# Scaling the sub-layer outputs by the post-norm root: from VectorE to GpSimd at the eight norm borders

## The chip, the cores and the metric

One core of a Trainium2 chip runs the whole program. The metric is the device time of one execution in microseconds (us). Its five engines run their own instruction queues and meet only through semaphores: TensorE (PE, with PEld for the loading of its stationary operand), VectorE (DVE), ScalarE (ACT), GpSimd (POOL) and SyncE (SP), which issues most of the transfers.

## The reference

Two layers of a streaming encoder, for 512 prompt rows and 64 sample rows at once. Each layer has four sub-layers (a SwiGLU feed-forward, a token mixer, cross-attention into 256 memory tokens, a second feed-forward). Around each of them stand two norms:

```python
def rmsnorm(x, g):
    xf = x.astype(jnp.float32)
    y = xf * lax.rsqrt(jnp.mean(xf * xf, axis=-1, keepdims=True) + EPS)
    return (y * g.astype(jnp.float32)).astype(x.dtype)

for l in range(DEPTH):
    h = rmsnorm(x, norm_pre[l, 0])
    x = x + 0.5 * rmsnorm(swiglu(h, ffn1_gu[l], ffn1_down[l]), norm_post[l, 0])
    h = rmsnorm(x, norm_pre[l, 1])
    ...
    x = x + rmsnorm(mix, norm_post[l, 1])
    h = rmsnorm(x, norm_pre[l, 2])
    x = x + rmsnorm(memory_attention(h, mem_k[l], mem_v[l], w_mq[l], w_mo[l]), norm_post[l, 2])
    h = rmsnorm(x, norm_pre[l, 3])
    x = x + 0.5 * rmsnorm(swiglu(h, ffn2_gu[l], ffn2_down[l]), norm_post[l, 3])
```

All of it is float32. The end of one sub-layer and the start of the next, where the post-norm, the residual addition and the next pre-norm meet, is called a border here.

## The kernel before

**Layout.** The residual `x`, the sub-layer's output `y` and the inputs of the products are kept feature-major: 8 tiles of 128 features (`KD = 8`, index k) by 576 rows (`T`), and each tile is worked on in two halves of 288 columns (`HALF`, index h). The products are made to float32's precision from pairs: `h_hi` and `h_lo` (a rounded value and what is left of it) and `w_hi` and `w_lo` for the weights, three matmuls of 128x128 by 288 for each pair of tiles. ScalarE makes the high parts and VectorE the low ones (`split` and `upcoming` for the weights, L1199; `pre_piece`, L860, and `low_piece`, L1207, for h). `h_lo` lies in the same memory as `y`: the low part of a tile takes the place of the output tile that is no longer needed.

**Borders.** There are eight, numbered pn = 0 to 7, four per layer: D1 and D2 end the feed-forwards, OUT the mixer, MO the cross-attention. TensorE's `close` computes the last output tile half by half; the mean squares are summed with matmuls against a matrix of ones (`post_sum`). For each half, ScalarE starts the root by Ln and Exp (`post_root`, L884 and L885), and VectorE mends it in one Newton step of three instructions (`newton`, L1213 to L1215), which leaves 1/rms in `rinv`. Then `update` goes through the 8 tiles of the half: `scaled` multiplies `y` by `rinv` (L1238), one tile ahead of the residual's step `x += weight * y` (L1247), and behind that comes the low part of the tile before (L1207). ScalarE waits for each `x` half-tile, makes `h_hi` and the square for the next pre-norm from it (L860, L863); TensorE sums the squares (`pre_sum`, L363) and in `opening` (L333) starts the next sub-layer's first two units, tile by tile: for each h and k it waits for that `h_hi` and that `h_lo`.

**What sets the order.** Each engine's order is written out by hand. Between the tiles of `update` stand other steps of VectorE at fixed places (the dictionary `beside`): the copy-out of the last tile's second half (`last_y`, L1232, which reads PSUM), the low parts of the next weights (`upcoming`), the Newton steps of the second half's post-norm (`post_root(pn, 1)`) and of the next pre-norm (`pre_root`). At OUT TensorE doesn't open the next sub-layer directly: it runs 8 memory units (L320) and puts two sums of squares behind each.

**GpSimd** does two things in the program before: at each border it adds the squares of tiles 1 to 6 into `acc` (`add_squares`, L1657, 128x576, six per border), and between the borders it issues loads and stores of caches and outputs.

Of the kernel before, what the change touches and what calls it, by code (L numbers as in the profile page):

```python
# [9 lines left out]
ALU = mybir.AluOpType  # L10
# [6 lines left out]
KD = D // P  # L17
# [62 lines left out]

NW = 3
HALF = [slice(0, HT), slice(HT, T)]

def hybrid_trunk(nc, i, o):
    ctx = ExitStack()
    with ctx:
# [103 lines left out]
        def sem(name):  # L190
            return ctx.enter_context(nc.semaphore(name))
# [11 lines left out]
        qsq_r, qsq_d, qye_r, rs_r = (sem(n) for n in ("pre_square_ready", "pre_square_summed", "pre_root_estimated", "pre_root_ready"))  # L203
        half_d, half_e = sem("last_tile_half_done"), sem("last_tile_half_emptied")
        x_r, hi_r, lo_r = sem("x_ready"), sem("h_hi_ready"), sem("h_lo_ready")
        y_r = sem("y_scaled")
        xt_d = sem("x_transposed")
        par_d, par_r = sem("gains_transposed"), sem("gains_ready")
        sg_r, pr_r, ahi_r, alo_r = (sem(n) for n in ("silu_ready", "inner_ready", "a_hi_ready", "a_lo_ready"))
# [973 lines left out]
        def _(v):  # L1183
# [3 lines left out]
            def link(ins):  # L1187

                chain[0] += 1
                ins.then_inc(dch, 1)  # L1190
                v.wait_ge(dch, chain[0])
# [29 lines left out]

            def post_root(pn, h):
                v.wait_ge(pye_r, 2 * pn + h + 1)
                link(newton(PX[1], h))

            def y_tile(pn, m):
                v.wait_ge(psq_r, (KD - 1) * pn + m + 1)
# [7 lines left out]
            def update(pn, weight, beside):  # L1235

                def scaled(h, k):
                    TT(y[:, k, HALF[h]], y[:, k, HALF[h]], rinv[:, HALF[h]], ALU.mult).then_inc(y_r, 1)  # L1238

                last = pn == 4 * DEPTH - 1  # L1240
                for h in range(2):
                    scaled(h, 0)
                    for k in range(KD):
                        if k + 1 < KD:
                            scaled(h, k + 1)
                        v.wait_ge(y_r, 2 * KD * pn + KD * h + k + 1)
                        STT(x[:, k, HALF[h]], y[:, k, HALF[h]], weight, x[:, k, HALF[h]], ALU.mult, ALU.add).then_inc(x_r, 1)  # L1247
                        if k and not last:
                            low_piece(pn + 1, h, k - 1)
                        if KD * h + k in beside:  # L1250
                            beside[KD * h + k]()
                    if not last:
                        low_piece(pn + 1, h, KD - 1)
# [396 lines left out]
        def _(pool):  # L1650
            def add_squares(pn):

                for m in range(1, KD - 1):
                    pool.wait_ge(psq_r, (KD - 1) * pn + m + 1)
                    if m > 1:
                        pool.wait_ge(acc_r, (KD - 2) * pn + m - 1)
                    nc.gpsimd.tensor_tensor(acc[:, :], acc[:, :], sq[:, m % 2, :], ALU.add).then_inc(acc_r, 1)  # L1657

            dma = pool.dma_start
            dma(lst[:, :, :], i["lm"].rearrange("n p m -> p n m")).then_inc(lm_l, 16)  # L1660
            for l in range(DEPTH):
                add_squares(4 * l)

                pool.wait_ge(tile_e, tile_base(l, "IN"))
                for c in range(2):
# [35 lines left out]
                dma(mtok[:, :, :], i["mem_prompt"][0].rearrange("(b p) d -> p b d", p=P)).then_inc(mem_l, 16)  # L1701
                dma(mv_s[:, :, :], i["cache_mem_v"][l, 0].rearrange("(b p) h d -> p b (h d)", p=P)).then_inc(cv_l, 16)
                add_squares(4 * l + 1)
                pool.wait_ge(mt_d, 4 * (l + 1))
                dma(mtok[:, :, :], i["cache_mem_k"][l, 0].rearrange("(b p) h d -> p b (h d)", p=P)).then_inc(ck_l, 16)
                pool.wait_ge(kr_e, 8 * (l + 1))
                dma(o["mem_v"][l, 0].rearrange("(b p) h d -> p b (h d)", p=P), mv_p[:, :, :]).then_inc(y_s, 16)
                dma(o["mem_k"][l, 0].rearrange("(b p) h d -> p b (h d)", p=P), mtok[:, :, :]).then_inc(kr_s, 16)
                add_squares(4 * l + 2)
                add_squares(4 * l + 3)  # L1710
            for b in range(NXA):
                pool.wait_ge(yt_e, b + 1)
                dma(o["y_p"][0][b * P:(b + 1) * P, :] if b < NCH else o["y_s"][0], xtok[0:rows(b), b, :]).then_inc(y_s, 16)
# [46 lines left out]
```

## Time and profile before

| | us |
|---|---|
| median of 3 runs | 2952.39 |
| lowest, highest | 2950.47, 2952.81 |
| the profiled execution, whole | 2951.26 |
| its span, first to last instruction | 2948.7 |

| engine | busy us in the span | share |
|---|---|---|
| TensorE, matmul | 2825.7 | 96% |
| TensorE, weight load | 2706.4 | 92% |
| VectorE | 1343.1 | 46% |
| ScalarE | 942.1 | 32% |
| GpSimd | 106.3 | 4% |

In the rows below, times stand in us from the span's start. A row of a timeline is an instruction: its start, its length, engine, line and operation, what it writes and reads (128x288 is a half-tile), how many alike are merged in it, and in brackets how long the engine had been idle before it and what ended that. Instructions of one engine overlap by a little: two half-tile instructions of VectorE that are recorded as 0.45 us each start 0.37 us apart. Busy time of TensorE is not time at its full rate; PEclk is the share of the full clock (2.4 GHz) that was granted, 0.50 is 1.2 GHz.

### The profile page before, as it was taken

The numbers are of one execution on the slowest core, as the hardware profiler recorded it, in microseconds if no ns is written. First come the engines' busy times: TensorE is split into PE (matmuls) and PEld (weight loads), VectorE is DVE, ScalarE is ACT, GpSimd is POOL, SyncE is SP. The second block draws the span as 40 slices with busy tenths as digits, with TensorE's granted clock in tenths as the row PEclk, the third lists the DMA queues.
The fourth block names the chain that finished last, engine by engine and source line by source line (L and its number), as shares of the span: only waits on it lengthen the run. The fifth ranks groups of instructions, "written<-read, shape, count | busy, mean of one in ns | idle before, by whom it ended". The sixth has DMA issues, their size and how long they took to land.

```text
span 2948.7 us, 47340 instructions
## 1 busy us (share of the span) xinstructions
PE 2825.7 (96%) x20946; PEld 2706.4 (92%) x20946; DVE 1343.1 (46%) x1803; ACT 942.1 (32%) x1347; POOL 106.3 (4%) x122
## 2 busy tenths in 40 slices
PE   8999999997998999999999999999979989999997
PEld 7999999995897899999999999999858968999997
DVE  5444225746553364442354442366556435444423
ACT  4222214325443242222232222242254334322221
POOL 0000000001100100000000000000001001000000
PEclk9999999997999999999999999999989999999999
DMA  3222322222332122232222232222223311222321
GB/s 110 85 78 85 89 76 66 65 76 45 108 115 79 58 58 85 78 90 80 80 66 85 79 92 81 72 72 58 74 69 108 108 50 58 86 79 85 91 80 62
DMA packets 420865, 233.03 MB, mean 79 GB/s; under 512 B 7092, under 2 KB 415704, under 8 KB 420728
## 3 DMA queue, kind: packets, MB, share of 16 engines
q1 hardware_dynamic: 414544, 210.33, 24.5%
q0 software_dynamic: 5952, 20.59, 2.4%
q8 instruction: 110, 1.80, 0.3%
q14 instruction: 27, 0.22, 0.0%
q10 hardware_dynamic: 232, 0.08, 0.0%
HBM read 219.44 MB, written 11.54 MB: 78 GB/s over the span
## 4 chain that ended last, share of the span: by engine, by line
PE 86%; DVE 7%; ACT 4%; DMA 2%; issue 1%; POOL 0%; ACTq 0%; DVEq 0%; POOLq 0%
PE PS L346 72%; PE PS L333 3%; PE PS L320 2%; PE PS L811 1%; PE PS L760 1%; DVE y L1238 1%; PE PS L500 1%; DVE w_lo L1199 1%; PE PS L363 1%; DVE x L1247 1%; DVE at_w L1529 1%; DMA out_dram<-proj 1%; ACT w_hi L851 1%; DVE h_lo L1207 1%; PE PS L608 1%
## 5 line engine op out<-in xcount | busy, mean ns | idle before, releaser
L1199 DVE TENSOR_TENSOR w_lo<-raw,w_hi 128x1024 fp32r<-128x1024 f32 (+1 forms) x372 | 490.5, 1319 | 904.0 <-ACT w_hi L851 902.4
L346 PE MATMUL PS<-h_hi,w_hi 128*128 128x288 f32 x3712 | 799.2, 297 | 2.0 <-ACT mvT L1131 1.0
L346 PE MATMUL PS<-h_hi,w_lo 128*128 128x288 f32 x3712 | 794.6, 296 | 0.0
L346 PE MATMUL PS<-h_lo,w_hi 128*128 128x288 f32 x3712 | 794.4, 296 | 0.0
L851 ACT ACTIVATE w_hi<-raw 128x1024 fp32r<-128x1024 f32 (+1 forms) x372 | 414.5, 1114 | 886.5 <-DMA raw<-in_ffn_down_dram 315.1
L346 PEld LDWEIGHTS PS<-h_hi,w_hi 128*128 128x128 f32 x3712 | 597.4, 189 | 5.2 <-issue 1.4
L346 PEld LDWEIGHTS PS<-h_lo,w_hi 128*128 128x128 f32 x3712 | 598.1, 189 | 0.0
L346 PEld LDWEIGHTS PS<-h_hi,w_lo 128*128 128x128 f32 x3712 | 598.1, 189 | 0.0
L346 PE MATMUL PS<-a_hi,w_hi 128*128 128x288 f32 x1232 | 263.9, 296 | 0.0
L346 PE MATMUL PS<-a_lo,w_hi 128*128 128x288 f32 x1232 | 263.8, 296 | 0.0
L346 PE MATMUL PS<-a_hi,w_lo 128*128 128x288 f32 x1232 | 263.7, 296 | 0.0
L346 PEld LDWEIGHTS PS<-a_hi,w_lo 128*128 128x128 f32 x1232 | 198.6, 189 | 0.0
L346 PEld LDWEIGHTS PS<-a_hi,w_hi 128*128 128x128 f32 x1232 | 198.6, 189 | 0.0
L346 PEld LDWEIGHTS PS<-a_lo,w_hi 128*128 128x128 f32 x1232 | 198.6, 189 | 0.0
L920 ACT ACTIVATE a_hi<-ut 128x576 f32 (+1 forms) x88 | 60.5, 687 | 283.8 <-DVE ut L1269 283.8
L1657 POOL TENSOR_TENSOR acc<-acc,sq 128x576 f32<-128x576 f32 x48 | 69.6, 1449 | 1932.8 <-ACT sq L877 1932.8
L916 ACT ACTIVATE sg<-gt 128x576 f32<-128x576 f32 x88 | 60.4, 686 | 199.6 <-DVE gt L1263 199.6
L1228 DVE TENSOR_SCALAR y<-PS,par 128x576 f32<-128x576 f32 x56 | 45.8, 818 | 158.6 <-ACT sq L877 134.8
L1453 DVE SCALAR_TENSOR_TENSOR proj<-PS,rinv 128x576 f32<-128x576 f32 x52 | 39.3, 758 | 162.2 <-PE PS L346 162.0
L1272 DVE TENSOR_TENSOR a_lo<-ut,a_hi 128x576 f32 (+1 forms) x88 | 66.7, 758 | 83.8 <-ACT a_hi L920 83.8
L860 ACT ACTIVATE h_hi<-x,par 128x288 fp32r<-128x288 f32 x128 | 67.8, 530 | 76.2 <-DVE x L1247 68.0
L363 PE MATMUL PS<-sqp,cst 128*128 128x288 f32 x256 | 87.4, 436 | 4.6 <-ACT sqp L863 4.6
(298 smaller groups left out, 3335.7 us busy)
## 6 DMA issues: line engine op xcount, KB each, us to landing
raw<-in_ffn_gu_dram SPq DMA_DIRECT2D x176, 512.0 KB, 3.8
raw<-in_ffn_down_dram SPq DMA_DIRECT2D x64, 704.0 KB, 4.3
raw<-in_w_in_dram SPq DMA_DIRECT2D x52, 512.0 KB, 3.8
raw<-in_w_out_dram SPq DMA_DIRECT2D x16, 512.0 KB, 3.6
raw<-in_w_mk_dram SPq DMA_DIRECT2D x16, 512.0 KB, 3.5
raw<-in_w_mv_dram SPq DMA_DIRECT2D x16, 512.0 KB, 3.5
raw<-in_w_mq_dram SPq DMA_DIRECT2D x16, 512.0 KB, 3.6
raw<-in_w_mo_dram SPq DMA_DIRECT2D x16, 512.0 KB, 3.6
```

The source lines that it names most:

```text
L320: m = mm(out, lhs(a, k), rhs(b, k), start=(first and n == 0), stop=(last and n == 3 * kt - 1))
L333: m = mm(PL[slot][:, h, 0:HT], wt(ws)(a, k), (hi, lo)[b][:, k0 + k, HALF[h]], start=(first and n == 0), stop=(last and n == 2))
L346: m = mm(PL[slot][:, h, 0:HT], wt(ws)(a, k), (hi, lo)[b][:, k0 + k, HALF[h]], start=(first and n == 0), stop=(last and n == 3 * kt - 1))
L363: mm(PX[0][:, h, 0:HT], ones, sqp[:, piece(pn, h, k) % 4, :], start=(k == 0), stop=(k == KD - 1)).then_inc(qsq_d, 1)
L851: A(whi(c % NW, slice(0, words)), rawu(c % NW, slice(0, words)), ACT.Copy).then_inc(whi_r, 1)
L860: A(h_hi[:, k, HALF[h]], x[:, k, HALF[h]], ACT.Copy, scale=gpre(l, n, k)).then_inc(hi_r, 1)
L916: A(sg[:, :], gt[:, :], ACT.Silu).then_inc(sg_r, 1)
L920: A(a_hi[:, at, :], ut[:, :].rearrange("p (o t) -> p o t", o=1), ACT.Copy).then_inc(ahi_r, 1)
L1199: TT(wlo(c % NW, w_), rawu(c % NW, w_), f32(whi(c % NW, w_)), ALU.subtract).then_inc(wlo_r, 1)
L1228: TS(halves(y[:, m, :]), PL[m % 2][:, :, 0:HT], gpost(pn // 4, pn % 4, m), None, ALU.mult).then_inc(tile_e, 1)
L1272: TT(a_lo[:, at, :], ut[:, :].rearrange(o1, o=1), f32(a_hi[:, at, :]), ALU.subtract).then_inc(alo_r, 1)
L1657: nc.gpsimd.tensor_tensor(acc[:, :], acc[:, :], sq[:, m % 2, :], ALU.add).then_inc(acc_r, 1)
```

## The change

GpSimd gets a new step, `scale`, that multiplies the half-tiles of `y` by `rinv`, behind its `add_squares` of the same border. VectorE keeps that product for the first two half-tiles of the first half (`OWN_Y = 2`) and leaves the other 14 of each border's 16 to GpSimd. VectorE's residual step waits for GpSimd's tile (`yp_r`) where it waited for its own (`y_r`). The last Newton instruction of a post-norm root now signals `prv_r`, for which VectorE and GpSimd both wait. The instructions of TensorE, ScalarE and the SyncE queue stay as they were. GpSimd's loads and stores of a border stay behind its work on that border, and so now stand behind `scale`.

```diff
+OWN_Y = 2
...
             def post_root(pn, h):
                 v.wait_ge(pye_r, 2 * pn + h + 1)
-                link(newton(PX[1], h))
+                newton(PX[1], h).then_inc(prv_r, 1)
+                v.wait_ge(prv_r, 2 * pn + h + 1)
...
                 for h in range(2):
-                    scaled(h, 0)
                     for k in range(KD):
-                        if k + 1 < KD:
-                            scaled(h, k + 1)
-                        v.wait_ge(y_r, 2 * KD * pn + KD * h + k + 1)
+
+                        if h == 0 and k == 0:
+                            for own in range(OWN_Y):
+                                scaled(0, own)
+                        if h == 0 and k < OWN_Y:
+                            v.wait_ge(y_r, OWN_Y * pn + k + 1)
+                        else:
+                            v.wait_ge(yp_r, (2 * KD - OWN_Y) * pn + KD * h + k - OWN_Y + 1)
                         STT(x[:, k, HALF[h]], y[:, k, HALF[h]], weight, x[:, k, HALF[h]], ALU.mult, ALU.add).then_inc(x_r, 1)
...
+            def scale(pn):
+
+                for h in range(2):
+                    pool.wait_ge(prv_r, 2 * pn + h + 1)
+                    for k in range(OWN_Y if h == 0 else 0, KD):
+                        nc.gpsimd.tensor_tensor(y[:, k, HALF[h]], y[:, k, HALF[h]], rinv[:, HALF[h]], ALU.mult).then_inc(yp_r, 1)
...
                 add_squares(4 * l + 2)
+                scale(4 * l + 2)
                 add_squares(4 * l + 3)
+                scale(4 * l + 3)
```

The order of VectorE's instructions at the first border (D1 of layer 0), from the first half's last Newton instruction on. Before:

```order
L1215 SCALAR_TENSOR_TENSOR rinv<-gt,rinv 128x288 [waits vector_step]
L1238 TENSOR_TENSOR y<-y,rinv 128x288 [waits vector_step]
L1238 TENSOR_TENSOR y<-y,rinv 128x288
L1247 SCALAR_TENSOR_TENSOR x<-y,x 128x288 [waits y_scaled]
L1238 TENSOR_TENSOR y<-y,rinv 128x288
L1247 SCALAR_TENSOR_TENSOR x<-y,x 128x288 [waits y_scaled]
L1207 SCALAR_TENSOR_TENSOR h_lo<-x,par,h_hi 128x288 [waits h_hi_ready]
L1238 TENSOR_TENSOR y<-y,rinv 128x288
L1247 SCALAR_TENSOR_TENSOR x<-y,x 128x288 [waits y_scaled]
L1207 SCALAR_TENSOR_TENSOR h_lo<-x,par,h_hi 128x288 [waits h_hi_ready]
```

The same place after (in the changed file the Newton step is L1217, the product L1241, the residual L1254, the low part L1209):

```order
L1217 SCALAR_TENSOR_TENSOR rinv<-gt,rinv 128x288 [waits vector_step]
L1241 TENSOR_TENSOR y<-y,rinv 128x288 [waits post_root_ready]
L1241 TENSOR_TENSOR y<-y,rinv 128x288
L1254 SCALAR_TENSOR_TENSOR x<-y,x 128x288 [waits y_scaled] x2
L1209 SCALAR_TENSOR_TENSOR h_lo<-x,par,h_hi 128x288 [waits h_hi_ready]
L1254 SCALAR_TENSOR_TENSOR x<-y,x 128x288 [waits y_scaled_by_pool]
L1209 SCALAR_TENSOR_TENSOR h_lo<-x,par,h_hi 128x288 [waits h_hi_ready]
L1254 SCALAR_TENSOR_TENSOR x<-y,x 128x288 [waits y_scaled_by_pool]
```

From the third tile on VectorE has two instructions per tile where it had three, and a wait for GpSimd ahead of each residual step.

GpSimd's order from the squares of the first border on, after (before, the DMA row with its wait stood right behind the row with x5):

```order
L1664 TENSOR_TENSOR acc<-acc,sq 128x576 [waits post_squares_added,post_square_ready] x5
L1671 TENSOR_TENSOR y<-y,rinv 128x288 [waits post_root_ready]
L1671 TENSOR_TENSOR y<-y,rinv 128x288 x5
L1671 TENSOR_TENSOR y<-y,rinv 128x288 [waits post_root_ready]
L1671 TENSOR_TENSOR y<-y,rinv 128x288 x7
L1682 DMA small<-in_state_conv_dram 128x2x1 [waits psum_tile_emptied]
```

Six products of the first half and eight of the second are new there, each group behind one wait for the root and with none between its tiles.

## Rows read from the trace of the kernel before

**Rows 1.** The page, busy time, share and instructions of each engine over the span:
```profile
PE 2825.7 (96%) x20946; PEld 2706.4 (92%) x20946; DVE 1343.1 (46%) x1803; ACT 942.1 (32%) x1347; POOL 106.3 (4%) x122
```
**Rows 2.** Timeline of TensorE at border D1 of layer 0, its idle times:
```profile
460.12 0.40 PE L333 MATMUL PS<-h_lo,w_hi 128*128 128x288 f32 x1 [0.52 <-DVE h_lo L1207]
...
466.53 0.41 PE L333 MATMUL PS<-h_lo,w_hi 128*128 128x288 f32 x1 [0.33 <-DVE h_lo L1207]
...
470.38 0.41 PE L333 MATMUL PS<-h_lo,w_hi 128*128 128x288 f32 x1 [1.47 <-DVE h_lo L1207]
```
**Rows 3.** Timeline of VectorE at the same border, one tile and the next's start:
```profile
449.88 0.45 DVE L1238 TENSOR_TENSOR y<-y,rinv 128x288 f32<-128x288 f32 x1
450.25 0.45 DVE L1247 SCALAR_TENSOR_TENSOR x<-y,x 128x288 f32<-128x288 f32 x1
450.62 0.52 DVE L1207 SCALAR_TENSOR_TENSOR h_lo<-x,par,h_hi 128x288 fp32r<-128x288 f32 x1
451.05 0.45 DVE L1238 TENSOR_TENSOR y<-y,rinv 128x288 f32<-128x288 f32 x1
```
**Rows 4.** Stretches at D1, MO, OUT: length, PE, PEld, DVE, ACT, POOL busy, PEclk, DMA:
```profile
447.60:473.00 25.40, 23.05 (x139) 20.02 (x137) 24.47 (x57) 17.05 (x39) 2.19 (x3) 1.00 0.16 45
1029.40:1056.20 26.80, 22.02 (x102) 17.76 (x100) 24.62 (x57) 17.00 (x38) 0.00 (x0) 0.81 0.07 20
805.50:840.40 34.90, 32.61 (x222) 27.85 (x222) 31.57 (x63) 24.25 (x52) 0.00 (x0) 1.00 0.40 121
```
**Rows 5.** Timeline of TensorE at MO, two pairs of tiles that follow each other:
```profile
1038.41 1.16 PE L363 MATMUL PS<-sqp,cst 128*128 128x288 f32 x2
...
1040.09 1.16 PE L363 MATMUL PS<-sqp,cst 128*128 128x288 f32 x2
...
1044.40 0.65 PE L363 MATMUL PS<-sqp,cst 128*128 128x288 f32 x2
...
1045.28 0.65 PE L363 MATMUL PS<-sqp,cst 128*128 128x288 f32 x2
```
**Rows 6.** Waits of TensorE at MO of layer 0 (1018 to 1062): us, times, longest:
```profile
PE PS L333 <- DVE h_lo L1207: 2.5, 3, 1.2
PE PS L333 <- ACT h_hi L860: 2.2, 2, 2.0
```
**Rows 7.** Waits of TensorE at OUT of layer 0 (784 to 846):
```profile
PE PS L363 <- ACT sqp L863: 2.3, 4, 1.0
```
**Rows 8.** Timeline of all engines beside GpSimd's last sum in layer 0's OUT:
```profile
797.96 1.43 POOL L1657 TENSOR_TENSOR acc<-acc,sq 128x576 f32<-128x576 f32 x1 [4.97 <-ACT sq L877]
797.99 0.82 DVE L1228 TENSOR_SCALAR y<-PS,par 128x576 f32<-128x576 f32 x1 [3.92 <-ACT sq L877]
798.86 1.61 DVE L1199 TENSOR_TENSOR w_lo<-raw,w_hi 128x1024 fp32r<-128x1024 f32 x1
```
**Rows 9.** Timeline of GpSimd, a fill of one element:
```profile
668.66 0.09 POOL L1681 MEMSET reset_a<- 128x1 f32 x1
```
**Rows 10.** Timeline of all engines beside GpSimd's first sum in layer 0's OUT:
```profile
762.32 1.23 DVE L1199 TENSOR_TENSOR w_lo<-raw,w_hi 128x1024 fp32r<-128x1024 f32 x1
...
762.92 1.91 POOL L1657 TENSOR_TENSOR acc<-acc,sq 128x576 f32<-128x576 f32 x1 [11.28 <-ACT sq L877]
```
**Rows 11.** Timeline of VectorE at the last border (D2 of layer 1):
```profile
2922.47 0.52 DVE L1232 TENSOR_SCALAR y<-PS,par 128x288 f32<-128x288 f32 x1 [5.20 <-ACT sq L880]
...
2927.20 0.46 DVE L1215 SCALAR_TENSOR_TENSOR rinv<-gt,rinv 128x288 f32<-128x288 f32 x1
...
2935.45 0.82 DVE L1247 SCALAR_TENSOR_TENSOR x<-y,x 128x288 f32<-128x288 f32 x2
```
**Rows 12.** The tile `mtok`, its reader after the load L1705: ns, first and last start:
```profile
L783 PE MATMUL PS<-cst,mtok x32: 272/273/328, 925.7 to 2377.3; 128*128 128x128 f32 x32
```
**Rows 13.** Stretches at D1 and MO of layer 0, columns as in rows 4:
```profile
466.00:471.00 5.00, 3.18 (x16) 2.12 (x14) 4.71 (x12) 3.45 (x7) 0.00 (x0) 1.00 0.01 3
...
1029.00:1036.00 7.00, 3.58 (x11) 2.09 (x12) 6.21 (x14) 4.27 (x9) 0.00 (x0) 0.81 0.27 78
...
1039.00:1042.00 3.00, 3.00 (x11) 2.57 (x10) 3.00 (x9) 2.40 (x7) 0.00 (x0) 0.50 0.00 0
```

More of the change, by code:

```diff
@@ L205, in hybrid_trunk @@
         x_r, hi_r, lo_r = sem("x_ready"), sem("h_hi_ready"), sem("h_lo_ready")
-        y_r = sem("y_scaled")
+        y_r, yp_r, prv_r = sem("y_scaled"), sem("y_scaled_by_pool"), sem("post_root_ready")
         xt_d = sem("x_transposed")
@@ L1662, in _ @@
                 add_squares(4 * l)
+                scale(4 * l)
                 pool.wait_ge(tile_e, tile_base(l, "IN"))
@@ L1703, in _ @@
                 add_squares(4 * l + 1)
+                scale(4 * l + 1)
                 pool.wait_ge(mt_d, 4 * (l + 1))
```

## Prediction

> **What bounds the kernel now.** The engines' busy times come first: TensorE is at 96%, VectorE at 46%, GpSimd at 4% [rows 1]. A share of VectorE's work is worth something only where TensorE waits for it, and those places are the eight borders. At D1 of layer 0 the timeline of TensorE shows idle times of 0.52, 0.33 and 1.47 us, all ended by an `h_lo` of VectorE [rows 2]; D2 of layer 0 and D1 of layer 1 repeat them. VectorE's own timeline says why: a tile costs it 451.05 - 449.88 = 1.17 us, 0.37 for `y`, 0.37 for `x` and 0.43 for `h_lo` from start to start [rows 3], and from the root at 447.6 to the last `h_lo` it is busy 24.5 of 25.4 us [rows 4]. TensorE needs 1045.28 - 1044.40 = 0.88 us per tile of three products and two sums at full clock [rows 5]. At these borders VectorE sets the pace. At MO TensorE waits 2.5 us for `h_lo` and 2.2 us for `h_hi` [rows 6]; at OUT 2.3 us for squares [rows 7]. At the last border VectorE alone stands between the last product and the output.
>
> **What is taken out.** 14 products of 0.37 us per border, 5.2 us of VectorE. Two stay, so that the first two tiles need no word from GpSimd. If that were all, a tile would cost VectorE 0.80 us, less than TensorE's 0.88, and the waits for `h_lo` would go.
>
> **What is added.** 14 products on GpSimd. Its 128x576 addition takes 1.43 us [rows 8]. No row shows a half-tile of it. Halving gives 0.72 us; with the 0.09 us of a one-element fill as fixed part [rows 9] it is (1.43 - 0.09) / 2 + 0.09 = 0.76. Left alone, GpSimd would keep up with VectorE's 0.80. It isn't left alone. In two places of the trace it meets a VectorE instruction that reads two operands from SBUF. At 762.92 it starts while a `w_lo` runs until 763.55, and takes 1.91 us [rows 10] instead of 1.43: 0.48 more, as though it had started at 763.40, 0.15 before the `w_lo`'s recorded end. At 798.86 a `w_lo` starts while GpSimd's addition runs until 799.39, and takes 1.61 us [rows 8] instead of 1.23 [rows 10]: 0.38 more, again as though it had started 0.15 before the other's end. The copy of `y` from PSUM just ahead lay wholly beside GpSimd and ended before it [rows 8], so it wasn't held back. Where VectorE reads two SBUF operands, the two engines **take turns, instruction by instruction**, and nothing is won by their running side by side. `x` (from y and x), `h_lo` (from x and h_hi), `w_lo` and the last two instructions of a Newton step are all of this kind.
>
> The Trainium skill, page "SBUF — State Buffer", section "Who interferes with whom", has this as a rule: a VectorE instruction with two SBUF inputs and a GpSimd instruction that reads SBUF exclude each other, and the later one blocks until the first is done. The trace agrees, by its 0.48 and 0.38 us. By the rule, `scalar_tensor_tensor` is held like `w_lo`, which no row shows; that gives the sum below, and without it the time would be that of the rival "no turns".
>
> **The sum at one border.** A GpSimd product holds VectorE off for its length less the 0.15: 0.72 - 0.15 = 0.57, up to 0.76 if nothing is saved. I take 0.65: both meetings showed the 0.15 saved, but a product's fixed part may well be more than a fill's. 14 of them are 9.1 us (8.0 to 10.6) in place of 5.2. Against that stands what they can lie beside: the `last_y` copy (0.43) and the first instruction of two Newton steps (2 x 0.47), which read PSUM, 1.4 us in all, and VectorE's idle time in the stretch [rows 4].
> - **D1, D2** (3 borders inside the program): 0.9 us idle, of which I let GpSimd use 0.4, since it mostly has no product left or no root yet. 9.1 - 5.2 - 1.4 - 0.4 = +2.1 (ends 8.0 - 5.2 - 1.4 - 0.9 = +0.5 and 10.6 - 5.2 - 1.4 = +4.0). After TensorE's last wait, for tile 4 of the second half [rows 2], it has only 0.88 us per tile of its own, so it passes this on nearly whole.
> - **MO** (2): 2.2 us idle, 1.1 used: +1.4 (-0.8 to +4.0). TensorE runs at half clock in the middle, which hides a part and leaves the end of the stretch as it is.
> - **OUT** (2): 3.3 us idle, 2.2 used: +0.3. But here TensorE is busy 32.6 of 34.9 us [rows 4] with work of its own and can't make up for the first `x`, ahead of which up to two products slip in (1.3 us): +1.0 (-1.9 to 4.0 + 1.3 = +5.3).
> - **The last border** (1): the first half's six products fit into the 5.2 us in which VectorE waits for the last tile [rows 11]. The second Newton step, with three `y` fewer ahead of it, ends at 2926.6 instead of 2927.7. Then 12 `x` of 0.37 and 8 products of 0.57 to 0.76 take turns: 9.0 to 10.5 us, end at 2935.6 to 2937.1 against 2936.3 now: +0.2 (-0.7 to +0.8).
>
> Together 3 x 2.1 + 2 x 1.4 + 2 x 1.0 + 0.2 = **+11.3 us**; all low ends give -4.6, all high ends +31. On the profiled execution's 2951.3 that is 2962.6; the median lies 1.1 higher, so **2963.7 us**. That all ends fall alike is unlikely; 2956 to 2974 is this case's own range.
>
> **What costs nothing.** The signal `prv_r` takes the place of a chain signal of the same kind. GpSimd's transfers stand behind `scale` now. The load of the memory keys goes out some 25 us later, near 825, and its reader starts at 925.7 [rows 12]; the states of convolution and recurrence have their readers in the mixer's later units. What is queued behind VectorE's waits for `yp_r` are its low parts, the weights' low parts and the Newton steps, and behind those ScalarE's squares and TensorE's tiles: the turns above are counted on that queue.
>
> **Rivals.**
> 1. **No turns for these instructions: faster.** For it: only `w_lo`, a `tensor_tensor`, is seen to meet GpSimd. Against it: `x` and `h_lo` read the same kind of operands. Then D1 and D2 lose their waits for `h_lo` (0.52 + 0.33 + 1.47 = 2.3 each), MO 1.7 of 2.5, OUT 1.0 of 2.3, and the last border ends 8 x 0.72 + 0.4 us after 2926.6, at 2932.8 instead of 2936.3. 3 x 2.3 + 2 x 1.7 + 2 x 1.0 + 3.5 = 15.8 less: 2936.6 us. It decides where a product delays VectorE by less than the 0.37 us that it frees.
> 2. **Turns, and the clock falls too: slower still.** At MO TensorE is busy 3.6 of the 7 us from 1029 on, its granted clock falls to 0.50, which is 1.2 GHz [rows 13], and a tile then takes 1040.09 - 1038.41 = 1.68 us instead of 0.88 [rows 5]. At D1 it is busy 3.2 of 5 us from 466 on and keeps 1.00 [rows 13]. With 2 us more idle there it may lose it: four tiles at 0.8 more, part of it behind VectorE, and the second unit's 24 matmuls doubled from 3.2 us. About +4 each, 3 x 4 = 12: 2976 us, and up to 2990 if OUT follows. This also covers GpSimd holding its turn over several products, so that a half's first `x` waits for most of them.
> 3. **The products fit into gaps.** GpSimd runs ahead as soon as the root is there, and VectorE's waits for ScalarE at MO and OUT lie open. With the low ends at these two and D's at about +1.5 it is 2947 to 2957 us, no difference that can be measured; middle 2953. It needs GpSimd to get nearly all idle time.
>
> That the change doesn't do what it says is excluded: the order of instructions has the 14 products on GpSimd.
>
> **Chances.** Turns alone 0.48 (2963.7), turns with the falling clock 0.22 (2976), gaps 0.14 (2953), no turns 0.16 (2936.6). About 0.2% (5.9 us) is what a measurement of this kernel can tell from no change. Faster 0.16; within 0.16 (the gaps, and the low edge of the forecast); slower 0.68. The range leaves out the faster case and the clock's tail: 2947 to 2988.
>
> **What would show it.** Right: `x` and `h_lo` rows beside GpSimd's that last 0.8 to 1.2 us instead of 0.45 and 0.52, the last `h_lo` of D1 near 475 instead of 472.5, TensorE idle over 4 us there. Wrong: `x` rows of 0.45 us while a product runs, and TensorE's waits for `h_lo` gone. The granted clock behind D1 and D2 decides rival 2; the first `x` at OUT tells how turns are given out.

## The result, and the profile after

| | us |
|---|---|
| kernel after, median of 10 runs (lowest, highest) | 2967.35 (2956.89, 2974.54) |
| kernel before beside it, median of 10 runs (lowest, highest) | 2949.68 (2941.14, 2958.70) |
| ratio, 95% interval | 1.0061, 1.0044 to 1.0079 |
| the profiled execution after, and its span | 2967.48, 2965.7 |

The changed kernel is slower, by 13.0 to 23.3 us (0.44% to 0.79% of 2949.68). The interval leaves out 1, so the slowdown is real, though small. The forecast was 2963.7, +11.3 us in its sum; the two medians lie 17.7 us apart. The page of the kernel after, busy time of each engine:

```profile
PE 2824.2 (95%) x20946; PEld 2701.6 (91%) x20946; DVE 1361.2 (46%) x1691; ACT 943.2 (32%) x1347; POOL 218.3 (7%) x234
```

VectorE has 112 instructions fewer (1803 before, [rows 1]) and is busy 18.1 us longer. So it isn't relieved. Its timeline at D1 of layer 0, from the root on, shows where (start, length, engine, line, what; the product is L1241, the residual L1254, the low part L1209, Newton L1215 to L1217, the copy of the last half-tile L1235):

```profile
439.01 1.44 DVE L1241 TENSOR_TENSOR y<-y,rinv 128x288 f32<-128x288 f32 x2
440.37 2.04 DVE L1254 SCALAR_TENSOR_TENSOR x<-y,x 128x288 f32<-128x288 f32 x2
442.33 1.07 DVE L1209 SCALAR_TENSOR_TENSOR h_lo<-x,par,h_hi 128x288 fp32r<-128x288 f32 x1
443.32 1.06 DVE L1254 SCALAR_TENSOR_TENSOR x<-y,x 128x288 f32<-128x288 f32 x1
444.30 1.05 DVE L1209 SCALAR_TENSOR_TENSOR h_lo<-x,par,h_hi 128x288 fp32r<-128x288 f32 x1
445.28 0.45 DVE L1254 SCALAR_TENSOR_TENSOR x<-y,x 128x288 f32<-128x288 f32 x1
...
446.95 0.52 DVE L1235 TENSOR_SCALAR y<-PS,par 128x288 f32<-128x288 f32 x1
...
449.09 0.52 DVE L1209 SCALAR_TENSOR_TENSOR h_lo<-x,par,h_hi 128x288 fp32r<-128x288 f32 x1 [0.45 <-ACT h_hi L862]
...
457.92 1.06 DVE L1209 SCALAR_TENSOR_TENSOR h_lo<-x,par,h_hi 128x288 fp32r<-128x288 f32 x1
458.90 0.45 DVE L1215 SCALAR_TENSOR_TENSOR gt<-PS,rinv 128x288 f32<-128x288 f32 x1
459.38 0.58 DVE L1216 SCALAR_TENSOR_TENSOR gt<-gt,rinv 128x288 f32<-128x288 f32 x1
460.00 0.94 DVE L1217 SCALAR_TENSOR_TENSOR rinv<-gt,rinv 128x288 f32<-128x288 f32 x1
...
463.31 1.23 DVE L1201 TENSOR_TENSOR w_lo<-raw,w_hi 128x1024 fp32r<-128x1024 f32 x1 [0.66 <-ACT w_hi L853]
```

GpSimd's timeline of the same stretch:

```profile
439.06 5.98 POOL L1671 TENSOR_TENSOR y<-y,rinv 128x288 f32<-128x288 f32 x6 [11.71 <-DVE rinv L1217]
452.97 7.65 POOL L1671 TENSOR_TENSOR y<-y,rinv 128x288 f32<-128x288 f32 x8 [7.94 <-DVE rinv L1217]
```

From 439.06 to 445.04 GpSimd runs its six products without a pause. In just that time VectorE's instructions start 0.98 us apart (442.33, 443.32, 444.30, 445.28) where the same kinds stood 0.37 and 0.43 apart before [rows 3]; the first one that starts behind the last product is back at 0.45. It is one for one: six products, six instructions that last 0.55 to 0.61 us longer. `gt<-PS,rinv` at 458.90 reads one operand from PSUM; it runs beside the second group and lasts 0.45 us. Its neighbour at 460.00 reads two from SBUF and lasts 0.94.

TensorE's timeline there, its idle times, which answer to [rows 2]:

```profile
445.41 0.40 PE L335 MATMUL PS<-h_lo,w_hi 128*128 128x288 f32 x1 [0.64 <-DVE h_lo L1209]
446.97 0.75 PE L359 MATMUL PS<-sq,cst 128*128 128x288 f32 x2 [0.68 <-ACT sq L882]
454.13 0.40 PE L335 MATMUL PS<-h_lo,w_hi 128*128 128x288 f32 x1 [1.27 <-DVE h_lo L1209]
461.91 0.40 PE L335 MATMUL PS<-h_lo,w_hi 128*128 128x288 f32 x1 [1.70 <-DVE h_lo L1209]
465.39 0.41 PE L335 MATMUL PS<-h_lo,w_hi 128*128 128x288 f32 x1 [1.10 <-DVE h_lo L1209]
```

Together 5.39 us where it was 2.32: 3.07 more. The stretch table that answers to the first row of [rows 4] (length; PE, PEld, DVE, ACT, POOL busy; PEclk, DMA):

```profile
439.00:464.40 25.40, 20.92 (x125) 17.81 (x123) 24.07 (x36) 14.76 (x33) 15.78 (x17) 1.00 0.17 44
```

VectorE is busy 24.07 us as before (24.47), but gets 36 instructions done in them where it did 57. TensorE keeps its full clock.

At OUT of layer 0 the rows of VectorE, then those of TensorE (before, its longest wait there was 1.0 us [rows 7]):

```profile
798.66 0.52 DVE L1235 TENSOR_SCALAR y<-PS,par 128x288 f32<-128x288 f32 x1
799.10 1.49 DVE L1201 TENSOR_TENSOR w_lo<-raw,w_hi 128x1024 fp32r<-128x1024 f32 x1
800.51 2.01 DVE L1241 TENSOR_TENSOR y<-y,rinv 128x288 f32<-128x288 f32 x2
802.45 2.01 DVE L1254 SCALAR_TENSOR_TENSOR x<-y,x 128x288 f32<-128x288 f32 x2
...
809.37 1.81 DVE L1201 TENSOR_TENSOR w_lo<-raw,w_hi 128x1024 fp32r<-128x1024 f32 x1
```

```profile
804.53 0.72 PE L365 MATMUL PS<-sqp,cst 128*128 128x288 f32 x2 [3.02 <-ACT sqp L865]
...
811.32 0.35 PE L322 MATMUL PS<-m_hi,w_hi 128*128 128x256 f32 x1 [1.15 <-DVE w_lo L1201]
...
816.97 0.36 PE L322 MATMUL PS<-m_hi,w_hi 128*128 128x256 f32 x1 [1.14 <-DVE w_lo L1201]
```

The weights' low part (1.49 us instead of 1.23) and the two own products (2.01 instead of 0.82) ahead of the first `x` are held, so that `x` starts 4.29 us behind the root instead of 2.82; and the low parts of the memory units' weights, held 0.6 us each, have become a wait of TensorE that wasn't there. At MO of layer 0 the two waits of [rows 6] are now:

```profile
PE PS L335 <- DVE h_lo L1209: 3.7, 6, 0.8
PE PS L335 <- ACT h_hi L862: 3.4, 1, 3.4
```

4.7 us have become 7.1. **The eight borders**, each measured from its first Newton root of a post-norm to the last root of the next pre-norm, the eighth to the end of the span:

| us, layer 0: D1, OUT, MO, D2; layer 1: D1, OUT, MO, last | sum |
|---|---|
| before: 29.13, 39.46, 30.56, 29.12; 29.12, 39.46, 30.87, 31.89 | 259.61 |
| after: 32.44, 43.08, 33.18, 32.45; 32.47, 43.08, 33.18, 32.96 | 282.84 |

That is +23.2 at the borders, while the spans differ by 17.0: the rest of the program was 6.2 us shorter in this pair of traces. Over the traces of this study the first root of the first border stands anywhere from 437.5 to 448.6 us, with the same instructions before it, and all that lies outside the borders takes from 2670 to 2689 us (before 2689.1, after 2682.9): the 6.2 us are within what it moves by from one execution to another. A border whose instructions are as before moves less: MO takes 30.2 to 30.9 us, and D1 29.1, but 30.5 to 30.7 us where TensorE's clock fell (below). The eight of them make 259.6 us in the trace of before, and 260.8 and 261.1 in the traces of `tokens` and `shadow_fills`, where VectorE's and TensorE's work is that of before.

### The profile page after: what moved, and what is told of

The parts are those of the page before. It is cut to its first block, busy times and chain, and to the rows that moved or that the text cites. A ratio compares the mean times of both kernels' runs of the same rounds, so it can differ in the third digit from the quotient of the medians.

```text
span 2965.7 us, 47352 instructions
## 1 busy us (share of the span) xinstructions
PE 2824.2 (95%) x20946; PEld 2701.6 (91%) x20946; DVE 1361.2 (46%) x1691; ACT 943.2 (32%) x1347; POOL 218.3 (7%) x234
## 4 chain that ended last, share of the span: by engine, by line
PE 87%; DVE 8%; ACT 3%; DMA 1%; issue 1%; POOL 0%; ACTq 0%; DVEq 0%; POOLq 0%
PE PS L348 72%; PE PS L335 3%; PE PS L322 3%; DVE x L1254 2%; PE PS L813 1%; DVE h_lo L1209 1%; PE PS L762 1%; PE PS L502 1%; PE PS L365 1%; DVE w_lo L1201 1%; DVE at_w L1536 1%; PE PS L610 1%; DMA out_dram<-proj 1%; PE PS L592 1%; DVE rinv L1217 0%
## 5 line engine op out<-in xcount | busy, mean ns | idle before, releaser
L1671 POOL TENSOR_TENSOR y<-y,rinv 128x288 f32<-128x288 f32 x112 | 112.0, 1034 | 112.5 <-DVE rinv L1217 112.5
```

The costliest lines, as they stand in the source:

```text
L1671: nc.gpsimd.tensor_tensor(y[:, k, HALF[h]], y[:, k, HALF[h]], rinv[:, HALF[h]], ALU.mult).then_inc(yp_r, 1)
```

## The experiments

My theory: each product of GpSimd takes its turn between two VectorE instructions that read two operands from SBUF, and holds VectorE off for about its own length. Rivals: no such turns; the price is the waits and signals; the price is what TensorE's clock does.

In the first group VectorE keeps all its products, and GpSimd does something beside them that nobody needs. What a border then gains or loses is the price of that company alone.

**GpSimd multiplies constants into a tile that nobody reads, 14 products per border.**

```diff
...
-                        nc.gpsimd.tensor_tensor(y[:, k, HALF[h]], y[:, k, HALF[h]], rinv[:, HALF[h]], ALU.mult).then_inc(yp_r, 1)
+                        if pn or h or k > 2:
+                            pool.wait_ge(yp_r, 14 * pn + KD * h + k - 2)
+                        nc.gpsimd.tensor_tensor(scratch[:, :], consts[:, 0:HT], consts[:, HT:2 * HT], ALU.mult).then_inc(yp_r, 1)
```

> The kernel before (VectorE keeps all 16 products of a border), and beside it GpSimd makes 14 products of 128x288 per border from constants into a scratch that nobody reads or waits for, behind the same root signal. Taking turns: each product still holds VectorE off for about 0.61 us wherever VectorE's instruction has two SBUF operands, 14 x 0.61 = 8.5 us per border and nothing given back; x, h_lo and y rows beside a product last about 1.06 instead of 0.45 us; D1 and D2 lengthen from 29.1 us (first root to the next pre-norm's last root) by 7 to 8.5, the program by 45 to 60 us. Rival (the loss comes from VectorE waiting for GpSimd's results): no wait exists here, so borders stay at 29.1, 39.5 and 30.6 us and the time within 3 us of before.

Measured: 3003.62 us, ratio 1.0212 (1.0166 to 1.0258). D1 of layer 0 takes 37.21 us instead of 29.13, within the range given; the time is 62 us above the kernel before, just over the 45 to 60. GpSimd's timeline at D1, then VectorE's, `x` beside a product and behind the last one:

```profile
439.31 5.98 POOL L1681 TENSOR_TENSOR scratch<-cst 128x288 f32<-128x288 f32 x6 [11.70 <-DVE rinv L1224]
```

```profile
442.59 1.06 DVE L1261 SCALAR_TENSOR_TENSOR x<-y,x 128x288 f32<-128x288 f32 x1
...
445.53 0.45 DVE L1261 SCALAR_TENSOR_TENSOR x<-y,x 128x288 f32<-128x288 f32 x1
```

VectorE has the instructions of before and TensorE none of its inputs from GpSimd, so the 8.1 us are the price of 14 products beside VectorE: 0.58 us each. No data is shared; it is not the tile `y` that they dispute.

**The same time of GpSimd in fills, which only write**, two per product:

```diff
-                        nc.gpsimd.tensor_tensor(scratch[:, :], consts[:, 0:HT], consts[:, HT:2 * HT], ALU.mult).then_inc(yp_r, 1)
+                        for n in range(2):
...
+                            nc.gpsimd.memset(scratch[:, :], 0.0).then_inc(yp_r, 1)
```

> The same as the shadow of products, but GpSimd fills the scratch 28 times per border (128x288 each, two fills for a product), so it writes SBUF and reads nothing. Taking turns on a read of SBUF: VectorE's rows stay at 0.45 and 0.52 us and the borders at 29.1 us (D), 39.5 (OUT), 30.6 (MO), time within 3 us of before. Rival (any activity of GpSimd in SBUF slows VectorE): its rows lengthen here as they do beside products.

Measured: 1.0011 (0.9993 to 1.0029), 2949.24 us. D1 takes 29.10. GpSimd works beside VectorE for 4.70 us (twelve fills) and then 6.27 us (sixteen) at this border, and no row of VectorE is longer: the mean of `x` over the program is 452 ns, as before.

**One-element fills, and VectorE waits for each of them** as it waits for products in the changed kernel:

```diff
+                        if h or k >= 2:
+                            v.wait_ge(yp_r, 14 * pn + KD * h + k - 1)
                         STT(x[:, k, HALF[h]], y[:, k, HALF[h]], weight, x[:, k, HALF[h]], ALU.mult, ALU.add).then_inc(x_r, 1)
...
+                        nc.gpsimd.memset(scratch[:, done:done + 1], 0.0).then_inc(yp_r, 1)
```

> VectorE keeps all products, but each of the 14 residual steps that wait for GpSimd in the changed kernel waits here too, for a signal that GpSimd gives with a fill of one element behind the same root. Taking turns: the wait by itself costs nothing, since the signals come at 0.1 us intervals well ahead of use; D1 stays at 29.1 us, the time within 3 us of before. Rival (the handover between engines costs): at least part of the +3.3 us of D1 appears here.

Measured: 1.0005 (0.9982 to 1.0027), 2948.18 us; D1 29.10. Waits and signals that come early cost nothing here.

**Is it the second operand?** `shadow_products` again, with `h_lo` from one operand (the subtraction of `h_hi` is left out):

```diff
-                STT(h_lo[:, k, HALF[h]], x[:, k, HALF[h]], gpre(pn // 4, pn % 4, k), f32(h_hi[:, k, HALF[h]]),
-                    ALU.mult, ALU.subtract).then_inc(lo_r, 1)
+                TS(h_lo[:, k, HALF[h]], x[:, k, HALF[h]], gpre(pn // 4, pn % 4, k), None, ALU.mult).then_inc(lo_r, 1)
```

> The shadow of products again, but h_lo is x times the gain alone, by a tensor_scalar with one SBUF operand (the subtraction of h_hi is left out, so h_lo holds the whole of h). Taking turns by operands: h_lo rows last about 0.5 us even beside a product, while x and y rows still last 1.06; the products pass during h_lo, so D1 falls from the shadow's 37.2 us to 33 to 35. Rival (any VectorE access to SBUF is held by GpSimd's reads): h_lo rows beside a product last 1.06 as in the shadow and D1 stays at 37.

Measured, in a single run: 2991.03 us, D1 35.44. It didn't go as expected; VectorE's timeline has the reason:

```profile
442.35 0.91 DVE L1216 TENSOR_SCALAR h_lo<-x,par 128x288 fp32r<-128x288 f32 x1
...
444.52 0.36 DVE L1216 TENSOR_SCALAR h_lo<-x,par 128x288 fp32r<-128x288 f32 x1
```

With one operand this instruction was still held, 0.91 beside a product against 0.36 alone. But 0.36 is less than the 0.51 of the form with two: it isn't the same instruction with an operand fewer, it runs faster. The run doesn't tell the two theories apart. (The Trainium skill, page "SBUF — State Buffer", section "Who interferes with whom", says that a VectorE instruction in a two-port mode contends with GpSimd as well, and that `tensor_scalar` can enter one. The trace agrees as far as these two rows go, 0.91 and 0.36; that it is such a mode isn't shown.)

**The clean form of that question.** The two operands stay, but the second comes from PSUM (with `min` for `subtract`, so that here too the low part isn't the reference's):

```diff
-                STT(h_lo[:, k, HALF[h]], x[:, k, HALF[h]], gpre(pn // 4, pn % 4, k), f32(h_hi[:, k, HALF[h]]),
-                    ALU.mult, ALU.subtract).then_inc(lo_r, 1)
+                STT(h_lo[:, k, HALF[h]], x[:, k, HALF[h]], gpre(pn // 4, pn % 4, k), PX[1][:, 0, 0:HT] if pn else f32(h_hi[:, k, HALF[h]]),
+                    ALU.mult, ALU.min if pn else ALU.subtract).then_inc(lo_r, 1)
```

> The shadow of products once more, with h_lo at the same instruction and rate as before but one of its two tensors from PSUM: x times the gain, then the minimum with the post-norm's sum of squares (which is larger), so the subtraction of h_hi is left out and h_lo holds the whole of h. Turns by operands: h_lo rows last 0.50 to 0.52 us beside a product, x and y rows 1.06; D1 33 to 36 us against 37.2. Rival (every VectorE instruction that reads SBUF is held): h_lo rows 1.06 too.

Measured, in a single run: 2996.9 us, D1 35.49. VectorE's timeline, then GpSimd's:

```profile
452.39 1.06 DVE L1261 SCALAR_TENSOR_TENSOR x<-y,x 128x288 f32<-128x288 f32 x1
453.37 0.50 DVE L1216 SCALAR_TENSOR_TENSOR h_lo<-x,par,PS 128x288 fp32r<-128x288 f32 x1
453.80 0.63 DVE L1248 TENSOR_TENSOR y<-y,rinv 128x288 f32<-128x288 f32 x1
454.35 1.05 DVE L1261 SCALAR_TENSOR_TENSOR x<-y,x 128x288 f32<-128x288 f32 x1
```

```profile
449.11 5.98 POOL L1681 TENSOR_TENSOR scratch<-cst 128x288 f32<-128x288 f32 x6 [11.70 <-DVE rinv L1224]
```

Six products run from 449.11 to 455.09. `x` before and behind is held (1.06, 1.05), `h_lo` between them isn't (0.50), and the product that ran beside it leaves only 0.18 us for the next instruction to wait (0.63 instead of 0.45). One `scalar_tensor_tensor` held, the same operation with an operand in PSUM not held, in the same microsecond: it is the second SBUF operand. Each such `h_lo` hides some 0.43 us; four of them meet a product at D1 (453.37 here, three in the second half), 4 x 0.43 = 1.7, and D1 is 37.21 - 35.49 = 1.72 shorter than in `shadow_products`. The Trainium skill, page "SBUF — State Buffer", section "Who interferes with whom", says that a VectorE instruction with at most one SBUF input, outside the two-port modes, doesn't contend with GpSimd; the 0.50 agrees.

**Is the price one per handover, or one per length?** `shadow_products` with each product cut into two of 144 columns:

```diff
-                        nc.gpsimd.tensor_tensor(scratch[:, :], consts[:, 0:HT], consts[:, HT:2 * HT], ALU.mult).then_inc(yp_r, 1)
+                            nc.gpsimd.tensor_tensor(scratch[:, 0:HT // 2], consts[:, 0:HT // 2], consts[:, HT:3 * HT // 2],
+                                                    ALU.mult).then_inc(yp_r, 1)
```

> The shadow of products with 28 products of half the width (128x144) per border, so the same elements in twice as many turns. If a turn is as long as the product's work (GpSimd's fixed part about 0.15 us, work 0.32 us per product), x rows beside one last about 0.45 + 0.32 = 0.77 and D1 is 37 to 39 us, as with 14 wide ones (37.2). If a handover has a price of its own, rows beside a product stay near 1 us and D1 exceeds 42.

Measured, in a single run: 2985.39 us, D1 35.87, below the range that I had given. VectorE's timeline beside the first of them:

```profile
441.24 0.75 DVE L1216 SCALAR_TENSOR_TENSOR h_lo<-x,par,h_hi 128x288 fp32r<-128x288 f32 x1
441.91 0.75 DVE L1248 TENSOR_TENSOR y<-y,rinv 128x288 f32<-128x288 f32 x1
442.58 0.74 DVE L1261 SCALAR_TENSOR_TENSOR x<-y,x 128x288 f32<-128x288 f32 x1
```

Each is held 0.24 to 0.30 us, half of the 0.55 to 0.61 beside a product of 288 columns. Twice as many turns at half the price: the length counts, and a handover by itself costs nothing that shows. That D1 is even 1.3 us shorter than with wide products comes from its second group, which lasts 10.67 us instead of 7.62 and so reaches into the Newton step at 460.30, whose three instructions are held by only 0.17 us in all, and from 0.3 us less idle time of VectorE.

In the second group the products are real, and their number and place change, each kernel with one of these four lines:

```diff
+def on_pool(pn, h, k):
+    return h == 1                                          # second_half: 8 per border
+    return h == 0 and k >= 2                               # first_half: 6 per border
+    return True                                            # all_pool: 16 per border
+    return pn == 4 * DEPTH - 1 and h == 0 and k >= 2       # last_first: 6 at the last border alone
```

> GpSimd makes only the 8 products of each border's second half, VectorE the 8 of the first. Turns at one product per VectorE instruction, 0.61 held for 0.37 freed: D1 29.1 + 8 x 0.24 = 31.0 us, all borders together +12 to +16. If instead the delay of a half's first x counted, D1 would lengthen by at least 2.5.

> GpSimd makes only tiles 2 to 7 of the first half. Turns: D1 29.1 + 6 x 0.24 = 30.5 us; OUT, where TensorE can't make up for a late first x, at least +2; the last border 1 to 2 us shorter, since its first half's products lie in VectorE's wait of 5.2 us; together +7 to +10.

> GpSimd makes all 16 products of each border (VectorE none). One turn of 0.61 us for each 0.37 us freed: D1 lengthens by 16 x 0.24 = 3.8 us over 29.1, so to 33.0, against 32.4 with 14, the time within 5 us of the changed kernel's. If the handover to VectorE's first residual step counts beyond a turn, D1 exceeds 33.5.

| kernel | median us | ratio (95%) | D1 | OUT | MO | last |
|---|---|---|---|---|---|---|
| before | 2949.68 | | 29.13 | 39.46 | 30.56 | 31.89 |
| `first_half` | 2956.48 | 1.0030 (1.0016 to 1.0045) | 31.07 | 42.23 | 31.09 | 30.59 |
| `second_half` | 2959.05 | 1.0053 (1.0035 to 1.0071) | 30.58 | 42.33 | 34.98 | 34.56 |
| after | 2967.35 | 1.0061 (1.0044 to 1.0079) | 32.44 | 43.08 | 33.18 | 32.96 |
| `all_pool` | 2966.24 | 1.0087 (1.0064 to 1.0111) | 32.81 | 42.50 | 33.23 | 32.16 |

(layer 0's borders; the medians belong to different chips, so compare the ratios.) At D1 the two halves add up: 1.94 + 1.45 = 3.39 against 3.31 for both. At OUT of layer 0 they don't: either half alone costs 2.8 to 2.9, both 3.6 (in layer 1 `first_half` costs 1.7). But the two layers differ in the clock: in `first_half` the granted clock over OUT is 0.92 in layer 0 and 1.00 in layer 1, so about 1.0 of the 2.8 goes with the clock there; in `second_half` it is 0.96 in both layers. MO in `second_half` is the dearest single border, +4.4, since its products start at 1024.18, while VectorE still has the first half's `y` and `x` before it:

```profile
1024.45 1.05 DVE L1260 SCALAR_TENSOR_TENSOR x<-y,x 128x288 f32<-128x288 f32 x1
1025.42 1.04 DVE L1215 SCALAR_TENSOR_TENSOR h_lo<-x,par,h_hi 128x288 fp32r<-128x288 f32 x1
```

So the first half pays for the turns, ahead of the second half's gain. The holds are 4.6 us against 8 x 0.37 = 3.0 taken out; the rest, 2.7 us, is idle time of VectorE (6.90 instead of 4.22), of which 2.0 is its wait for the next pre-norm's first root (2.60 instead of 0.60), which hangs on TensorE's sums. Here rival 2 is seen at work: over the 17 us from 1020 on the granted clock is 0.54 (row below), and over the same 17 us of the kernel before, counted from the root (1032.6 to 1049.6), it is 0.70. How much of the 4.4 is the clock's wasn't separated.

```profile
1020.00:1037.00 17.00, 11.87 (x34) 8.45 (x32) 16.20 (x27) 8.62 (x21) 7.77 (x8) 0.54 0.00 0
```

Against what was expected: `all_pool` came out at D1 as given (32.81 for 33.0); its eight borders take 282.1 us, those of the changed kernel 282.8, and the two ratios' intervals overlap. `second_half` has a shorter D1 (30.58 for 31.0) but costs 20.7 us over all borders, where 12 to 16 was given, most of the surplus at OUT and MO. `first_half` has a longer D1 (31.07 for 30.5) and costs 11.3 over all, where 7 to 10 was given. The turns were in these forecasts, the growth of VectorE's idle time was not: at D1 of layer 0 it goes from 2.97 to 3.40 us in `first_half` and to 3.86 in `second_half`.

**Where no instruction of VectorE is in the way.** At the last border GpSimd's first-half products have 5.2 us in which VectorE waits.

> GpSimd makes six products at the last border alone, in its first half, where VectorE has 5.2 us of idle time between the root and the last tile. Turns: no product meets a VectorE instruction, so 6 x 0.37 = 2.2 us less in VectorE's chain to the output; the other borders as before; last border 31.9 - 2.2 = 29.7 us, time 2 us lower, less than the rounds can tell. Rival (GpSimd's products always cost): last border 32 or longer.

Measured: 2940.16 us, ratio 0.9985 (0.9969 to 1.0000); the last border 30.97 instead of 31.89. The timeline of GpSimd, and VectorE's next instruction:

```profile
2906.57 4.62 POOL L1678 TENSOR_TENSOR y<-y,rinv 128x288 f32<-128x288 f32 x6 [11.70 <-DVE rinv L1223]
```

```profile
2911.69 0.52 DVE L1241 TENSOR_SCALAR y<-PS,par 128x288 f32<-128x288 f32 x1 [5.20 <-ACT sq L888]
```

They end at 2911.19, half a us before VectorE starts. From the first root to the last `x` VectorE now takes 17.24 us (2906.03 to 2923.27) instead of 19.46: the full 6 x 0.37 = 2.2 us. Only 0.9 of them reach the end of the span (the last border was to take 29.7 us), since TensorE's last 24 transposes, which took 3.33 us before, now take 4.40, at a granted clock of 0.64:

```profile
2923.33 4.40 PE L842 MATMUL PS<-cst,x 128*128 128x128 f32 x24 [2.22 <-DVE x L1260]
```

It is the only placing of the products that isn't slower than before, and its gain can't be told from none.

**The changed kernel once more**, beside the kernel before on another chip:

> The changed kernel, a second trace. Turns with products one for one: D1 and D2 again at 32.4 to 32.5 us, OUT at 43.1, MO at 33.2; what differs between the two traces at a border is the granted clock, not VectorE's rows.

Measured, in a single run: 2965.02 against 2941.19 us, +23.8. Its borders are 32.42, 43.05, 33.17, 32.43; 32.41, 43.07, 33.14, 32.43, in sum 282.12: within 0.8 us of the first trace, and 22.5 above those of before. The borders repeat; of the kernel before there is no trace on this chip, so the +23.8 of two single runs can't be split up. Where between the interval's 13 us and the 24 us of this pair the true price lies stays open; the two medians of ten runs each say 17.7.

## Why the prediction was right, and where its sum was off

**The mechanism** held: turns, one instruction for one, for `scalar_tensor_tensor` as for `tensor_tensor`. `shadow_products`, `shadow_fills`, `tokens` and `psum_min` leave neither rival 1 (its D1 would have been 2.3 us shorter, and is 3.3 longer) nor a price of waiting standing. The rows named in advance came out so: `x` and `h_lo` of 1.05 to 1.07 us where 0.8 to 1.2 was given; TensorE's idle time at D1 5.39 where over 4 was given; the last `h_lo` of D1 stands 467.11 - 438.52 = 28.59 behind the root instead of 472.46 - 447.11 = 25.35, which puts it at 475.7 on the clock of before, where 475 was given.

**The sizes.** VectorE's time at a border can be taken apart into work, holds (what the starts of its instructions lie further apart than the same kinds do in the trace of before) and idle time, from its timeline's rows:

| at one border | D1 | MO | OUT |
|---|---|---|---|
| holds, forecast (9.1 - 1.4) | 7.7 | 7.7 | 7.7 |
| holds, measured | 7.8 | 7.8 | 7.9 |
| products taken out | -5.2 | -5.2 | -5.2 |
| idle time, forecast | -0.4 | -1.1 | -2.2 |
| idle time, before and measured | 2.97 to 3.64: +0.7 | 4.22 to 4.24: 0.0; layer 1, 4.54 to 4.24: -0.3 | 5.06 to 5.98: +0.9 |
| a late first `x`, forecast | | | +0.7 |
| sum, forecast | +2.1 | +1.4 | +1.0 |
| border, measured | +3.3 | +2.6, +2.3 | +3.6, +3.6 |

The holds are right to 0.2 us, though by two errors that cancel. A product costs 0.60 (8.4 us of holds for 14 in `shadow_products` at D1), not 0.65; and of the 1.4 us that it was to lie beside, only some 0.6 were found. Six products are over at 445.04, before `last_y` at 446.95 and the Newton step at 451.46; only the Newton step at 458.90 met one.

**The step that failed is the idle time.** "VectorE's idle time in the stretch", of which I let GpSimd use 0.4, 1.1 and 2.2 us, was used at no border but layer 1's MO (0.3 us), and grew at two kinds of them. GpSimd's products go out in one burst behind the root, just when VectorE has work without a gap, and are over when its gaps come. Then the other half of the same fault: once the burst is over, VectorE has two instructions per tile instead of three and runs into ScalarE. Its new idle times are the 0.45 for `h_hi` at 449.09 and the 0.66 for `w_hi` at 463.31, instead of 0.29 and 0.24 before. So the price is paid at once and in full, and a part of the 5.2 us bought with it goes into waiting. At MO TensorE's waits are longer too: its longest wait for `h_hi` rose from 2.0 [rows 6] to 3.4 us.

Set against the forecast this is 10.0 - 6.3 = 3.7 at the D borders, 4.9 - 2.8 = 2.1 at MO, 7.2 - 2.0 = 5.2 at OUT and 0.9 at the last, 11.9 of the 23.2 - 11.3. The range's high ends (+4.0 at D and MO, +5.3 at OUT) hold those of the seven; the last border's +0.8 doesn't hold its 1.1.

That the time came nearer than the borders is luck. The forecast of 2963.7 lies 3.7 us under the measured median. Of the increase it misses 6.4 us (11.3 against 17.7), and 2.7 of them went away because the kernel before ran by that much below the 2952.39 from which the forecast was counted. Of the borders' increase in the trace it misses 11.9.

**OUT** was the largest miss. I had argued that its free time would take up 2.2 us and had priced only a late first `x`. The first `x` was late indeed (1.47 us later behind the root, where up to 1.3 was priced; 3.02 us of idle TensorE against 0.96), but the low parts of the weights are two-operand instructions too: each time a product falls on one, TensorE's memory units wait, 1.15 and 1.14 us.

**The last border**: forecast +0.2, measured +1.1. VectorE's part lay in its range. From the first root to the last `x` it takes 19.07 us, 0.4 less than before, where 0.2 more was the middle. In its timeline the twelve `x` and, in GpSimd's, the eight products:

```profile
2942.52 9.29 DVE L1254 SCALAR_TENSOR_TENSOR x<-y,x 128x288 f32<-128x288 f32 x12
```

```profile
2942.56 7.83 POOL L1671 TENSOR_TENSOR y<-y,rinv 128x288 f32<-128x288 f32 x8 [4.66 <-DVE rinv L1217]
```

But TensorE's last 24 transposes took 5.38 us, where in the trace of before the same 24 take 3.33 (to 2939.65):

```profile
2951.86 5.38 PE L836 MATMUL PS<-cst,x 128*128 128x128 f32 x24 [2.27 <-DVE x L1254]
```

The granted clock there, last but two in the row:

```profile
2943.50:2957.00 13.50, 8.81 (x40) 7.95 (x40) 8.30 (x11) 4.10 (x4) 8.63 (x12) 0.50 0.25 99
```

The granted clock, 0.50 or 1.2 GHz, fell while TensorE stood idle for 6.8 us and stayed there until the transposes were done. Before, it fell in an idle time of 7.25 us too, and was back at 1.00, 2.4 GHz, for these 24 transposes. In the second trace of the changed kernel it came back in the middle of them:

```profile
2949.79 4.27 PE L836 MATMUL PS<-cst,x 128*128 128x128 f32 x24 [2.27 <-DVE x L1254]
```

They took 4.27 us and the border 32.43, +0.5, inside the range's +0.8. Which of the two levels they meet was not in my sum; in both traces of the changed kernel, and in `last_first`, they met the lower one for a part or all of the way. That the clock decides here is read from the rows and was not tried by itself.

**Rival 2** didn't come at the D borders: the stretch 439 to 464.4 was granted 1.00, with idle times up to 1.70 us, and so were the other D borders inside the program in both traces of the changed kernel. In `last_first`, `tokens` and `shadow_fills`, where nothing slowed layer 1's D1, that border took 30.7 instead of 29.1 us; at such a border in `last_first` (D1 of layer 0, 30.5 us) the granted clock was 0.57 from 462 to 466, right behind an idle time of 1.48 us. So the fall comes in some executions with an idle time that the kernel before has too, and didn't come in these two traces of the changed kernel with more. Where it comes at a D border, it costs 1.3 to 1.6 us, not the 4 of the rival. **Rival 3** needed low ends at MO and OUT; both came out in the upper half.

## What to carry to other kernels

An engine with free time is a helper only if its work doesn't go through what the busy engine uses: here a GpSimd product of two SBUF operands costs VectorE 0.60 us beside any instruction that reads two of them, and frees 0.37. Ask of each moved instruction not how long the busy engine idles in the stretch, but what stands in its queue in the very microseconds in which the helper runs; a burst behind a signal meets the signal's other waiters. What moves without that price is work that falls into a wait of VectorE (the last border's first half, 2.2 us off VectorE's chain, though in the kernel's time it can't be told from none), that meets its reads of PSUM, or that only writes.

## What the runs showed of the hardware

- GpSimd and VectorE alternate instruction by instruction: both queues full, each VectorE instruction with two SBUF operands starts 0.98 us behind the last, with one product of 128x288 between them. Neither engine keeps the turn. VectorE was first at D1 of the changed kernel (439.01 against 439.06); in `psum_min` GpSimd was (464.26, beside a read of PSUM), and the `x` and `y` from 466.27 on last 1.07 and 1.06 us all the same.
- The hold scales with length: 0.55 to 0.61 us for 288 columns, 0.24 to 0.30 for 144. A handover alone has no price that shows.
- An fp32 product of 128x288 takes GpSimd some 0.8 us when nothing is in its way (six in 4.62 us, their starts 0.77 apart). The hold is 0.2 us shorter than that.
- A `tensor_scalar` from SBUF to SBUF, one operand, 128x288, takes VectorE 0.36 us alone and 0.91 beside a product: one operand less doesn't free it from the turns, where it runs faster for it.
- Fills on GpSimd, 4.70 us of them beside VectorE's instructions of both kinds, cost it nothing.
